# Moving a page step's values product next to the following scores, and splitting the own positions' products

### What does this kernel compute?

```python
s_past = latent_scores(q_lat, q_rope, ckv_past, kr_past)
s_new = latent_scores(q_lat, q_rope, c_kv, k_rope)
...
p = jax.nn.softmax(jnp.concatenate([s_past, s_new], axis=-1), axis=-1).astype(c_kv.dtype)
return (jnp.einsum('bhqk,bkl->bqhl', p[..., :past], ckv_past)
        + jnp.einsum('bhqk,bkl->bqhl', p[..., past:], c_kv))
```

### What does the change do?

The values product of step n now stands at the place of the scores of step n+1, directly in front of them (the loop calls `v_step`, `k_turn`, `k_step` in this order at a place). The last values product stays behind the units. `own_step` is split: its scores come in two groups of four samples, behind `gen_n` and behind `gen_k`, and its row products stay behind the last values product. VectorE's program follows the places by itself.

```diff
-V_AT = [place_behind(DONE[q] + GAP) for q in T_AT[:-1]]
+V_AT = K_AT[1:]
...
-            def own_step():
-
-                pe.wait_ge(s_cse, 2)
-                pe.wait_ge(s_ep, STEPS)
-                for r in range(2):
-                    for bb in range(4):
...
+            def own_scores(r):
+                if r == 0:
+                    pe.wait_ge(s_cse, 2)
+                    pe.wait_ge(s_ep, STEPS)
+                for bb in range(4):
+                    b = 4 * r + bb
+                    for c in range(KKV):
+                        mm(ps[32 * bb:32 * bb + 32, 4, r:r + 1], qlat[:, c, b, :], hT[:, B_CKV + c, NPR + b:NPR + b + 1],
+                           start=(c == 0), stop=False)
+                    mm(ps[32 * bb:32 * bb + 32, 4, r:r + 1], qrz[0:32, 0, b, :], krs[:, b:b + 1], start=False, stop=True)
+
+            def own_rows():
...
             own_turn()
             gen_n(0, 0)
+            own_scores(0)
             gen_k(0, 0)
+            own_scores(1)
             v_step(STEPS - 1)
-            own_step()
+            own_rows()
             gen_r(0)
```

### What did one profiled run look like?

One profiled execution on the slowest core, in us unless ns is written; L12 is line 12 of the kernel. 1 busy time (PEld: TensorE's weight loads), 2 busy tenths in 40 slices (PEclk: granted clock), 3 DMA queues, 4 the chain that ended last, 5 costly groups with the idle time before them and its releaser, 6 DMA issues.

```text
span 968.2 us, 13931 instructions
## 1 busy us (share of the span) xinstructions
PE 933.2 (96%) x5256; PEld 556.1 (57%) x5256; DVE 427.5 (44%) x981; ACT 247.0 (26%) x531; POOL 96.8 (10%) x146
## 2 busy tenths in 40 slices
PE   9999999999999999999999999989999999798997
PEld 7777777777777766555678745443333333233344
DVE  0311467867634228677642243583111211113784
ACT  1122222032135015565740001032111111012335
POOL 0011211211211200000000000001121111110000
PEclk9999999999999989999999999999999999899999
DMA  9866888998797711011114793258999999999601
GB/s 378 335 246 232 280 301 308 325 351 287 271 353 250 281 44 47 28 39 42 42 53 173 316 422 134 107 204 305 419 424 422 422 425 421 425 418 353 247 24 65
DMA packets 65417, 247.38 MB, mean 256 GB/s; under 512 B 11301, under 2 KB 12206, under 8 KB 56358
## 3 DMA queue, kind: packets, MB, share of 16 engines
q1 hardware_dynamic: 46742, 191.29, 50.8%
q0 software_dynamic: 13216, 35.28, 10.0%
q10 hardware_dynamic: 5392, 19.93, 5.5%
HBM read 240.85 MB, written 18.05 MB: 267 GB/s over the span
## 4 chain that ended last, share of the span: by engine, by line
PE 78%; DMA 13%; DVE 5%; ACT 2%; issue 1%; SPq 1%; DVEq 0%; ACTq 0%; POOLq 0%
PE ps L905 21%; DMA arena<-in_wexp 10%; PE ps L1374 8%; PE ps L1294 6%; PE ps L1396 4%; PE ps L1223 4%; PE ps L1501 3%; PE ps L993 3%; PE ps L964 3%; PE ps L1078 3%; PE ps L896 3%; PE ps L1102 2%; PE ps L1042 2%; PE ps L1059 1%; PE ps L968 1%; PE ps L1510 1%
## 5 line engine op out<-in xcount | busy, mean ns | idle before, releaser
L905 PE MATMUL ps<-arena 128*128 128x260 f32 x928 | 216.9, 389 | 0.3 <-DMA arena<-in_w 0.3
L905 PEld LDWEIGHTS ps<-arena 128*128 128x128 f32 x928 | 174.6, 192 | 35.9 <-issue 8.8
L1374 PE MATMUL ps<-arena 128*64 128x512 f32 x576 | 129.3, 602 | 10.0 <-DMA arena<-in_wexp 8.5
L1374 PEld LDWEIGHTS ps<-arena 128*64 128x64 f32 x576 | 42.2, 138 | 84.7 <-issue 82.1
L1874 DVE SCALAR_TENSOR_TENSOR arena<-arena,vec 128x512 f32<-128x512 f32 x120 | 81.7, 746 | 0.0
L2555 POOL DMA_DIRECT2D arena<-in_kv x96 | 51.7, 539 | 265.6 <-issue 259.5
L1396 PE MATMUL ps<-arena 128*64 128x512 f32 x288 | 65.8, 598 | 3.9 <-DMA arena<-in_wexp 3.9
L2381 DVE TENSOR_TENSOR arena<-ps,arena 128x256 f32<-128x256 f32 x18 | 7.6, 425 | 127.8 <-ACT arena L1732 127.8
L1294 PE MATMUL ps<-arena 128*128 128x512 f32 x128 | 58.4, 601 | 0.0
L1223 PE MATMUL ps<-arena 128*128 128x260 f32 x224 | 49.3, 382 | 0.0
L1223 PEld LDWEIGHTS ps<-arena 128*128 128x128 f32 x224 | 42.6, 190 | 6.5
(11 more groups left out here) (356 smaller groups left out, 1162.0 us busy)
## 6 DMA issues: line engine op xcount, KB each, us to landing
arena<-in_wexp SPq DMA_DIRECT2D x26, 2048.0 KB, 25.8
arena<-in_kv SPq DMA_DIRECT2D x160, 272.0 KB, 9.3
arena<-in_wexp SPq DMA_DIRECT2D x36, 1024.0 KB, 26.6
arena<-in_kv POOLq DMA_DIRECT2D x96, 272.0 KB, 7.3
arena<-in_w ACTq DMA_DIRECT2D x35, 512.0 KB, 7.1
arena<-in_wexp SPq DMA_DIRECT2D x16, 512.0 KB, 8.9
arena<-in_wo SPq DMA_DIRECT2D x8, 512.0 KB, 3.7
arena<-in_w_out SPq DMA_DIRECT2D x4, 1024.0 KB
```

Of the source, the lines that this page charges most:

```text
L905: y = mm(ps[:, b + h, 0:TH], w[:, k], xT[:, k, h * TH:(h + 1) * TH], start=(k == 0), stop=(k == KD - 1))
L1374: y = mm(ps[64 * x:64 * x + 64, 2, :], xgT[:, k, 64 * x:64 * x + 64], wx[slot][:, x, k * 512:(k + 1) * 512], start=(k == 0), stop=(k == KD ...
```

### How fast was the old version?

| what | before |
|---|---|
| median of three runs | 970.06 us |
| the profiled execution, span | 968.2 us |
| TensorE matmul busy | 933.2 us (96%) |
| TensorE weight load busy | 556.1 us (57%) |
| VectorE / ScalarE / GpSimd busy | 427.5 / 247.0 / 96.8 us |
| chain that ended last: TensorE / DMA / VectorE | 78% / 13% / 5% |

### Did it help?

New time over old: 1.0144, so slower.

The change makes the kernel slower: 982.46 us (median of six runs, 979.94 to 986.05) against 969.77 us for the kernel before on the same chip, a ratio of 1.0144 with a 95% interval of 1.0125 to 1.0162. The profiled execution of the changed kernel has a span of 979.2 us, 11.0 us more than that of before.

A forecast was written before the change was run, and what follows sets the result against it. The prediction took TensorE's chain through the halves of the units to set the time. Gains of 4.8 and 1.3 us less losses of 0.3 and 1.5 us gave 4.3 us saved: 965.8 us, range 962.0 to 970.8 us.

The forecast's parts named there:

- Saved visits to groups of 32 columns: On TensorE, values products placed in front of scores using the same groups: 15 visits of 0.32 us fall away, 4.8 us.
- a saved wait for VectorE's copy: The values product no longer catches up with VectorE's copy of the probabilities: a wait of 1.3 us in two steps saved.
- The page load: From the values product's end to the last page landing: some 16 us, against a window of about 15.6 us in short periods.
- stalls of 1.5 us in all: Small stalls expected in the short periods of three halves, where the page load must land before the scores: 1.5 us lost.
- The way to the other side: Loads of 17.5 us if pages and weights share queues; six or seven periods stall 2 us: 975 us; chance of slower 0.15.
- The split of the own products: The own scores go in and out of groups of 32 columns once more: 0.3 us lost.

### Why was the prediction wrong?

The main cause: the load of the next pages no longer fits between one step's scores and the next. With the values product of a step moved directly in front of the next scores, the page slot comes free one or two halves of a unit later. From that moment it took 17.3 to 18.7 us, in the seven steps that had to wait, until the pages were there and the scores could start. A period of three halves lasts 15.6 us, so TensorE waits about 2 us in each of the six of them, and 1.26 us in one of 17.4 us: seven waits, 14.5 us, where before it waited for no page. In all seven the scores start 0.09 us after the last of SyncE's pages has landed. It is shown from two sides. With every product at its old place and only the start of the load held back to the same moment, the kernel took 982.23 us, against 968.73 us for the kernel before in the same job. With the changed order and only ten of sixteen pages loaded, it took 960.80 us, against the same 968.73 us, while the kernel before gained nothing by loading only those ten (968.04 against 969.09 us).

Point by point:

- **Saved visits to groups of 32 columns, forecast 4.8 us, and a saved wait for VectorE's copy, forecast 1.3 us.** The mechanism held: with the shorter load on both sides the page steps take 273.9 instead of 279.5 us, 5.6 us less. That is less than the 6.1 us of the two terms, and it is the wait that was mis-sized: its row counted 1.3 us in two entries, but they were one pause, seen on the weight loads (0.85 us) and on the products (0.44 us); only 0.44 us of it were TensorE's. The Trainium skill, "TensorEngine Tiling (Array Packing)", section Key Properties, says that changing the tiling mode drains TensorE. This trace agrees: a half behind the values product took 3.70 us, one behind full tiles 3.51 us.
- **The page load, forecast 16 us, and stalls of 1.5 us in all. This is the step that failed.** The forecast added 1.2 us to SyncE's first issue, 5.5 us for ten issues, and 9.3 us from issue to landing. The 9.3 us was the median over all pages; the scores wait for the last. In the longest load after the change, SyncE set out its tenth page 7.2 us after the values product ended, and that page landed 11.40 us after that: 18.6 us. In the mean of the seven loads that ended in a wait, the three terms were 1.2, 5.9 and 10.7 us, and the scores started 17.9 us after the release. The window of 15.6 us was right; against it a load of 16 us means a stall of 0.4 us, and one of 17.9 us a stall of 2.3 us. The change did not slow the load: in the kernel before, the very load that gave the 1.2 and the 5.5 us had its last page land 11.4 us after its issue, 18.1 us in all, so the trace that the forecast read already showed a load longer than the new window. The 1.5 us do not follow from the forecast's own terms either: six stalls of 0.4 us are 2.4 us. The Trainium skill, "DMA: Bandwidth & Descriptors", section Issuing engines are not separate DMA queues, says that transfers of SyncE, ScalarE and GpSimd run on the same 16 DMA engines and interleave. The runs agree: with GpSimd's six pages left out, SyncE's pages landed in 4.3 us (median from 100 to 300 us), where they took 8.2 us.
- **The price of a stall was set at its length.** Behind two of the seven waits the clock was down as well: behind idle times of 2.47 and 2.04 us the granted clock was 0.63, and the scores took 3.54 and 3.49 us instead of 1.9, 3.2 us more together.
- **The way to the other side was named, and given too little.** The forecast told of loads of 17.5 us and stalls of 2 us in six or seven periods, 975 us; seven stalls, most of them of about 2 us, are what happened. By the forecast's own terms that case comes to 976 to 978 us (5.8 us of gains against 12 to 14 us of stalls), not 975. It left out the slow scores and the period of three and a half halves, which waited 1.26 us, and the measured time was 982.46 us. The chance of 0.15 was too low for a window that the forecast itself put 0.4 us below the load.
- **The split of the own products, forecast a loss of 0.3 us.** It gained: alone it took 966.99 us against 968.73 us. In the kernel before, the granted clock behind the thin own products (one column each) was 0.56, and the ten records behind them, four of the row products and six of the prompt's next products, took 6.9 us; with the split it was 1.00 and they took 3.8 us. The page before had an 8 in the clock's row for that slice, the fifteenth, and the forecast did not use it.

In the profiles, the parts add up. The page steps of the changed kernel take 19.2 us more than with the shorter load (293.1 against 273.9 us): 14.5 us are the waits, and 4.7 us the scores behind them, which take 3.5 us twice and 1.9 us five times instead of 1.72 us. Less 5.4 us of saved visits and wait (273.9 against 279.3 us before) that is the 13.8 us lost there, and less the 2.5 us behind the units 11.3 us, against 11.0 us between the two profiled executions.

Open: what decides whether the clock falls. Behind idle times of 1.98, 2.02 and 3.11 us in the changed kernel the scores kept their 1.9 us; with the values products moved alone, those behind waits of 2.09, 2.41, 3.89 and 4.51 us were slow, and those behind 2.14 and 2.72 us were not. Behind the unsplit own products the clock was down in three profiles (0.56 before, 0.54 with the values moved alone, 0.62 before with ten pages) and not down in a fourth, with the load held back (1.00). So the split's gain is measured, and its mechanism is read from the rows, but not tested by itself.

### What carries over to other kernels?

An instruction that frees a buffer is also the start of the next load: before moving it later, work out the load from release to last landing, and use the slowest transfer of a group, not the median of all. Where the same load already runs in the kernel before, its time from release to last landing can be read there, as the 18.1 us here, even though nothing waits for it. A load that by the estimate is as long as its window (16 us against 15.6 us) should be priced as a stall in every short period, with the clock's loss on top. If an entry of waits counts several times, look whether they are one pause seen on two queues of the same engine.

### What was not expected of the hardware?

Within one load the pages take very different times: in one load of the kernel before, SyncE's ten took 2.7 to 11.4 us from issue to landing, with a median of 9.7 us. A low clock can follow thin products as it follows an idle time: in the kernel before, TensorE was busy through the own scores of the eight samples (2.70 of 2.70 us), and yet the granted clock of the 7.3 us behind them was 0.56, as low as behind an idle time of 2.47 us in the changed kernel (0.63). And a shorter load was worth nothing where it fitted (968.04 us against 969.09 us) and 21.7 us where it did not (982.46 to 960.80 us, in two jobs whose kernel before differed by 1.0 us), though the share of the DMA engines in use from 60 to 330 us was 0.85 before the change and 0.80 after it.
